# Down groups of a two-layer decoder trunk: another order of VectorE's work and of Pool's second weight sums at each group's opening

### Which function is being tuned?

```python
def swiglu(h, w_gate, w_up, w_down):
    return (jax.nn.silu(h @ w_gate) * (h @ w_up)) @ w_down
...
xp = xp + swiglu(rmsnorm(xp, norm_ffn[i]), w_gate[i], w_up[i], w_down[i])
xs = xs + swiglu(rmsnorm(xs, norm_ffn[i]), w_gate[i], w_up[i], w_down[i])
```

### Which lines change?

The steps of a group's opening are listed separately for TensorE (kind `dpm`) and for VectorE (kind `dpe`); TensorE's order of products stays what it was. VectorE has `d3` of pair 0 in the last up matrix, after that matrix's product 7. Then it takes the addition of product 5 first, then of product 1, then T2, T3, the additions of 3 and 6, then T4, and so on. Before, `d3`, T2, T3 and T4 all stood ahead of the first addition. Pool's sums for pair 1 stood in the last up matrix; now they stand behind product 2 of pair 0, and a wait for that product is added.

```diff
@@ -383,7 +383,7 @@
         def dsum(g, pr):
             def add():
                 if pr < 2:
-                    p.dhold[l, g, pr] = p.hold[pr] + p.hold[pr + 1]
+                    p.dhold[l, g, pr] = p.hold[pr] + p.hold[pr + 1] if pr == 0 else p.dhold[l, g, 1]
                 else:
                     p.dhold[l, g, pr] = (("dp", l, g, pr - 2, 6),)
                 p.step("ds", l, g, pr)
@@ -427,7 +427,7 @@
                 elif more and k == n - 2:
                     late = {4: shift(g, "a")}
                 elif more and k == n - 1:
-                    late = {1: dsum(g, 0), 5: dsum(g, 1)}
+                    late = {1: dsum(g, 0), 7: lambda g=g: p.step("d3", l, g, 0)}
                 matrix(mine[k], mine[k + 1] if k + 1 < n else None, early if k == 0 else {}, late, g and k == 0)
             if not more:
                 p.pools["G"] = [0, 1, 2, 3, 4, 5]
@@ -435,25 +435,33 @@
                     p.step("mem1")
                 sweep(("dn", l, g), nid, TL, 4, ws)
                 break
+            p.dhold[l, g, 1] = p.hold[1] + p.hold[2] + (("dp", l, g, 0, 2),)
             p.hold[0], p.hold[1], p.hold[2] = (("dp", l, g, 6, 6),), (("dp", l, g, 7, 6),), (("dp", l, g, 7, 6),)
             spread(g + 1)
             r = p.rot - 1
             p.rot = r
             home = {"A": (2 * ((r + 1) % 3), 6), "C": 2 * ((r + 2) % 3), "B": 2 * (r % 3)}
 
-            def dp(pr, i, g=g, home=home):
-                p.step("dp", l, g, pr, i)
+            def dp(pr, i, kind="dp", g=g, home=home):
+                p.step(kind, l, g, pr, i)
                 if i in (1, 5, 2):
                     ch = DCHAIN[i]
                     p.take(("dc", l, g, pr, ch), home["A"][pr % 2] if ch == "A" else home[ch], True)
                 if i == 4:
                     p.ends["wdw", l, g, pr] = (("dp", l, g, pr, 4), len(p.steps) - 1)
 
-            p.step("d3", l, g, 0)
-            p.step("tx", l, g, "b")
-            for i in (1, 5, 2, 3):
-                dp(0, i)
-            for pr in range(7):
+            for pr, i in ((0, 1), (0, 5), (0, 2), (0, 3), (0, 6), (1, 1), (0, 7), (1, 5), (0, 4), (1, 2), (1, 3)):
+                dp(pr, i, "dpm")
+                if (pr, i) in ((0, 2), (0, 6)):
+                    dsum(g, 1 if i == 2 else 2)()
+            for what in ((0, 5), (0, 1), "2", "3", (0, 3), (0, 6), "4", (0, 7), (0, 2), (1, 1), (1, 5), "d3", (0, 4), (1, 2), (1, 3)):
+                if what == "d3":
+                    p.step("d3", l, g, 1)
+                elif len(what) == 1:
+                    p.step("tx", l, g, "b", what)
+                else:
+                    p.step("dpe", l, g, *what)
+            for pr in range(1, 7):
                 dp(pr, 6)
                 if pr + 2 < 8:
                     dsum(g, pr + 2)()
@@ -1063,8 +1071,9 @@
                         for j in range(NB[l]):
                             i = e.matmul(banks[b0 + j][:, 0:n], lhsT=wt[:, k, :], rhs=(X7[l][k // 4][:, k % 4, n * j:n * j + n] if i_ == 7 else x[:, k, n * j:n * j + n]), start=i_ in OPENS and k == 0, stop=k == 7, skip_group_check=i_ not in OPENS)
                     done(i, "mm", ("mm", ("sp", w, l, f, i_)))
-                elif kind == "dp":
+                elif kind in ("dp", "dpm"):
                     _, l, g, pr, i_ = s
+                    s = ("dp", l, g, pr, i_)
                     (h0, h1), R, f0 = HV[l], RING[l], GROUPS[g][0]
                     key, chain = ("wdw", l, g, pr), ("dc", l, g, pr, DCHAIN[i_])
                     blocks = W(key, (4, 512))
@@ -1591,7 +1600,8 @@
                             q.wait_ge(("out", pe))
                             done(tt(RING[l][:, j + 1, a1:b1], silu_of(l, f, 1, 1), tmp[l][1], ALU.mult), "dve_out", ("prod", l, f, 1, 1))
                 elif kind == "tx":
-                    _, l, g, part = s
+                    _, l, g, part = s[:4]
+                    ops = s[4] if len(s) > 4 else "234"
                     (a0, b0), (a1, b1) = HV[l]
                     R, f0 = RING[l], GROUPS[g][0]
                     if part == "1":
@@ -1605,19 +1615,23 @@
                         for k in (r0, r0 + 1, 4 + r0, 5 + r0):
                             fed(q, l, f0 + k, 0)
                             fed(q, l, f0 + k, 1)
-                        q.wait_ge(("t1", l, g))
-                        done(tt(T2s[l][j], R[:, 4 + r0:6 + r0, a1:b1], T1s[l][:, r0:r0 + 2, :], ALU.subtract), "dve_tx", ("t2", l, g, part))
-                        done(tt(R[:, r0:r0 + 2, a1:b1], R[:, 4 + r0:6 + r0, a1:b1], R[:, r0:r0 + 2, a1:b1], ALU.subtract), "dve_tx", ("t3", l, g, part))
-                        q.wait_ge(("t2", l, g, part))
-                        done(tt(T4s[l][j], R[:, 4 + r0:6 + r0, a0:b0], T2s[l][j], ALU.subtract), "dve_tx", ("t4", l, g, part))
+                        if "2" in ops:
+                            q.wait_ge(("t1", l, g))
+                            done(tt(T2s[l][j], R[:, 4 + r0:6 + r0, a1:b1], T1s[l][:, r0:r0 + 2, :], ALU.subtract), "dve_tx", ("t2", l, g, part))
+                        if "3" in ops:
+                            done(tt(R[:, r0:r0 + 2, a1:b1], R[:, 4 + r0:6 + r0, a1:b1], R[:, r0:r0 + 2, a1:b1], ALU.subtract), "dve_tx", ("t3", l, g, part))
+                        if "4" in ops:
+                            q.wait_ge(("t2", l, g, part))
+                            done(tt(T4s[l][j], R[:, 4 + r0:6 + r0, a0:b0], T2s[l][j], ALU.subtract), "dve_tx", ("t4", l, g, part))
                 elif kind == "d3":
                     _, l, g, pr = s
                     blocks = W(("wdw", l, g, pr), (4, 512))
                     q.wait_ge(("w", ("wdw", l, g, pr)))
                     q.wait_ge(("ds", l, g, pr, "S1"))
                     done(tt(blocks[:, 2, :], blocks[:, 0, :], blocks[:, 2, :], ALU.subtract), "dve_d3", s)
-                elif kind == "dp":
+                elif kind in ("dp", "dpe"):
                     _, l, g, pr, i_ = s
+                    s = ("dp", l, g, pr, i_)
                     row, h = DBLOCK[i_]
                     a, b = HV[l][h]
                     chain = ("dc", l, g, pr, DCHAIN[i_])
```

### Where does the old version spend its time?

One profiled execution on the slowest core, in us unless ns is written; L12 is line 12 of the kernel. 1 busy time (PEld: TensorE's weight loads), 2 busy tenths in 40 slices (PEclk: granted clock), 3 DMA queues, 4 the chain that ended last, 5 costly groups with the idle time before them and its releaser, 6 DMA issues.

```text
span 2815.8 us, 55986 instructions; the slowest of 8 cores (2779.3 to 2815.8 us)
## 1 busy us (share of the span) xinstructions
PE 2662.4 (95%) x20836; PEld 1969.8 (70%) x20836; DVE 1781.2 (63%) x3053; ACT 512.6 (18%) x1364; POOL 684.2 (24%) x962
## 2 busy tenths in 40 slices
PE   4999999999999999999989989999999999999996
PEld 1556666687878778787856654568787877878783
DVE  1434433777677777767773556577767677776767
ACT  2222310310101101010143454331010110101013
POOL 0012301004031130403203666400403123040310
PEclk8989999999999999999999999999999999999999
DMA  8455648054444444444544542604444444444433
GB/s 198 102 91 83 106 54 143 6 89 74 83 75 83 76 76 78 74 80 76 80 101 85 101 77 35 122 12 86 77 84 69 83 76 76 80 74 81 76 61 128
DMA packets 80190, 232.87 MB, mean 83 GB/s; under 512 B 11488, under 2 KB 24352, under 8 KB 79904
## 3 DMA queue, kind: packets, MB, share of 16 engines
q0 software_dynamic: 61648, 204.79, 42.8%
q1 hardware_dynamic: 18272, 24.41, 2.9%
HBM read 424.80 MB, written 11.11 MB: 155 GB/s over the span
## 4 chain that ended last, share of the span: by engine, by line
PE 87%; DVE 5%; issue 3%; DMA 2%; ACT 1%; SPq 1%; DVEq 0%; POOL 0%; ACTq 0%; POOLq 0%
PE bank L1064 38%; PE bank L846 27%; PE bank L1116 18%; DVE sbe_rx L1337 2%; DMA sbe_rx<-xe 1%; DVE sbe_rc L1337 1%; PE bank L978 1%; ACT sbe_rc L1144 1%; DVE sbe_rx L1340 1%; DMA sbe_rk<-cmk 1%; SPq L1781 1%; DVE sbe_rb L1340 0%; PE bank L866 0%; ACT sbe_rn L1144 0%; DVE bank L1354 0%
## 5 line engine op out<-in xcount | busy, mean ns | idle before, releaser
L1337 DVE TENSOR_TENSOR sbe_rx<-sbe_rx,bank 128x544 f32<-128x544 f32 (+2 forms) x848 | 551.1, 655 | 255.1 <-PE bank L846 125.9
L1337 DVE TENSOR_TENSOR sbe_rc<-sbe_rc,bank 128x544 f32<-128x544 f32 (+3 forms) x552 | 382.9, 696 | 477.7 <-PE bank L1064 348.6
L1144 ACT ACTIVATE sbe_rc<-bank 128x544 f32<-128x544 f32 (+7 forms) x248 | 140.0, 567 | 1695.8 <-PE bank L1064 1112.8
L846 PE MATMUL bank<-sbe_ra,sbe_rs 128*128 128x364 bf16 (+2 forms) x2704 | 438.4, 319 | 9.7 <-ACT sbe_ra L1144 6.4
L846 PEld LDWEIGHTS bank<-sbe_ra,sbe_rs 128*128 128x128 bf16 x2704 | 262.0, 98 | 165.7 <-issue 26.2
L846 PE MATMUL bank<-sbe_rb,sbe_rs 128*128 128x364 bf16 (+1 forms) x1680 | 272.7, 318 | 0.2 <-issue 0.2
L1064 PE MATMUL bank<-sbe_ra,sbe_rc 128*128 128x272 bf16 x2016 | 254.1, 279 | 0.0
L1064 PE MATMUL bank<-sbe_rb,sbe_rc 128*128 128x272 bf16 x2016 | 254.1, 279 | 0.0
L846 PEld LDWEIGHTS bank<-sbe_rb,sbe_rs 128*128 128x128 bf16 x1680 | 161.4, 98 | 93.9 <-issue 4.7
L1064 PEld LDWEIGHTS bank<-sbe_ra,sbe_rc 128*128 128x128 bf16 x2016 | 197.3, 98 | 36.3
L1064 PEld LDWEIGHTS bank<-sbe_rb,sbe_rc 128*128 128x128 bf16 x2016 | 197.3, 98 | 36.3
(11 more groups left out here) (192 smaller groups left out, 3291.0 us busy)
## 6 DMA issues: line engine op xcount, KB each, us to landing
sbe_rs<-w_up POOLq DMA_DIRECT2D x77, 512.0 KB, 5.8
sbe_rs<-w_gate POOLq DMA_DIRECT2D x77, 512.0 KB, 6.2
sbe_rs<-w_down_pairs POOLq DMA_DIRECT2D x73, 512.0 KB, 6.4
sbe_rs<-conv_w_in POOLq DMA_DIRECT2D x37, 512.0 KB, 9.2
sbe_rs<-w_out_a POOLq DMA_DIRECT2D x32, 320.0 KB, 4.5
sbe_rs<-attn_w_in POOLq DMA_DIRECT2D x20, 512.0 KB, 6.9
sbe_rx<-xe SPq DMA_DIRECT2D x8, 728.0 KB, 18.4
y<-sbe_rx SPq DMA_DIRECT2D x8, 728.0 KB, 3.8
```

What stands on the lines that cost most here:

```text
L846: i = e.matmul(out, lhsT=lhs(k), rhs=rhs(k), start=k == 0, stop=k == n - 1)
L1144: return e.activation(out=out, in_=in_, func=func, **kw)
L1337: return e.tensor_tensor(out=out, in0=a, in1=b, op=op)
```

### What were the times without the change?

| | |
|---|---|
| time before, median of 3 runs | 2815.82 us |
| time of the profiled execution | 2817.4 us |
| its span on the slowest core | 2815.8 us |
| spans of all cores | 2779.3 to 2815.8 us |
| PE busy | 2662.4 us (95%) |
| DVE busy | 1781.2 us (63%) |
| ACT busy | 512.6 us (18%) |
| POOL busy | 684.2 us (24%) |
| share of PE in the chain that ended last | 87% |
| of it L1064 (gate and up products), L846, L1116 (down products) | 38%, 27%, 18% |

### Faster or slower?

Run time went down by 1.0%.

The kernel after the change took 2786.34 us (median of 4 runs, 2785.57 to 2788.68). Its ratio to the kernel before is 0.9897, with a 95% interval from 0.9873 to 0.9921: 1.0% faster. Times and ratios in this document leave out runs in which a die of the chip was disturbed. The span of the profiled execution fell from 2815.8 to 2784.5 us, 31.3 us.

A forecast was written before the change was run, and what follows sets the result against it. TensorE was taken as the bound, losing about 5.5 us at each of ten openings waiting for VectorE and at a lower clock. Saving about 4.3 us each, 43 us in all, gave 2815.8 to 2773 us, range 2760 to 2792 us.

The forecast's parts named there:

- the move of Pool's sums: Pool's second sums wait for the third product, freeing VectorE's last activation product: 1.52 us, neighbours about 0.72.
- TensorE stands still behind VectorE's queue: After a down group's third product TensorE waits 3.79 us for VectorE; ten openings, the wait's row totals 42.3 us.
- two additions ahead of the one that frees the fourth product: VectorE's queue before the change, said to hold four weight and activation sums and two additions ahead of that one.
- The clock: Behind each opening's stop the granted clock is 0.69 for 5.5 us, about 1.7 us more, saved in part or whole.
- The stop before the fourth product: Activation product ends near 647.1 us, addition near 647.8; fourth product follows the third, ending at 647.98, with nearly no stop.
- 1.8 to 3.8 us of idle time: Idle time saved per opening, after the part that Pool's moved sums may take back.
- about 4.3 us, ten times 43 us: Total saving per opening, idle time plus clock, and over ten openings: from 2815.8 to 2773 us.
- the two stops "of about 1 us": Would appear if the subtractions for products 6 and 7 each wait for a Pool sum, from 648.0 to 651.6.
- 0.41 us weight subtraction: Second block's subtraction on VectorE, moved up into VectorE's idle time, out of the fourth product's way.
- The other side: Pool and VectorE block each other, the stop is only cut up, clock still falls: about 2818 us; no separate chance given.

### Why was the prediction right in direction and too large in size?

**The main cause.** The kernel became 1.0% faster because VectorE adds product 5 to the result ahead of the three activation subtractions T2, T3, T4, and no longer behind them. TensorE's fourth product of a down group waits for that addition. Before, it stopped for 3.79 us in the first opening; with VectorE's new order alone (Pool's sums left where they were) the stop is 0.92 us and the kernel takes 2778.22 us, against 2787.58 us for the whole change and 2817.04 us for the kernel before, all on one chip. With the move of Pool's sums alone it takes 2818.97 us: no gain.

**What bounds the stretch.** The prediction said that TensorE stands still behind VectorE's queue at each of ten openings, and then gets a lower clock. The trace after bears this out: the ten openings with their groups became 32.1 us shorter, the whole gain. One reading was off without harm to the sum: it put two additions ahead of the one that frees the fourth product, and there was one. In the kernel before the fourth product starts at 651.77, behind the second of the additions that begin at 650.29.

**The clock.** It was counted with about 1.7 us per opening (a granted clock of 0.69 for 5.5 us). That term came back in full: before, slow matmuls cost about 18 us in the ten openings together, and after the change no matmul of the ten ran at the lower level, across stops of 1.0 us. With Pool's move alone the stop of 3.72 us stayed, and so did a clock of 0.68 behind it.

**The stop before the fourth product.** The last activation product was to end near 647.1 us, the addition near 647.8 us, with nearly no stop. In the trace after, where everything lies 1.54 us earlier, the product ends at 645.56 and the fourth product starts at 646.50, 0.21 us behind an unbroken run (a product's pace is 0.93 us). This was right.

**Where it failed: the size of the idle time saved.** The prediction took "1.8 to 3.8 us of idle time" per opening and with the clock "about 4.3 us, ten times 43 us". Measured is 29.5 us in all. The clock's part was right (1.8 us per opening). The idle time saved, counted from start to start of TensorE's products, was 1.4 us on average and 1.3 us in the first opening, less than the low end of the prediction and about half of the 2.6 us that its sum holds.

Two things went wrong. First, the two stops "of about 1 us" were named as a possibility, and the sum then took a value between none and both. Both came in each of the ten openings, because Pool's sums start at the end of the third product, just where T2 and T3 stand, and Pool has three of them in a row: T2 took 1.43 us and T3 1.67 us, in place of 0.71. Each stop reads 1.00 us as a wait, which counts from the modelled end of the product before, and adds 1.15 to 1.16 us to the distance between starts. Second, smaller delays were left out: 0.21 us before the fourth product, and 0.34 us in place of 0.21 before a later one, where products wait for additions that VectorE is late with. In the first opening the old stop of 3.79 us cost 3.95 us between starts; less 1.15, 1.16, 0.21 and 0.13 us, 1.3 us is left. With Pool's second sums cut to 8 columns, T2 and T3 took 0.72 us and the kernel 2772.78 us. So the forecast of 2773 us is about the time of this change without its collision.

**A step that was credited with a gain and had none.** The prediction booked the move of Pool's sums as help, since it frees VectorE's last activation product (1.52 us). It does free it (0.72 us), and the fourth product starts 0.9 us sooner than with VectorE's order alone. But the products behind it, 6 and 7, each stop for 1.00 us, where with VectorE's order alone product 6 stopped for 0.29 us and product 7 started only 0.2 us late. In the balance the move costs about 9 us (2787.58 against 2778.22 us). The 0.41 us weight subtraction moved into idle time was also taken as a help; with it back at the head of the opening the kernel takes 2786.95 us, against 2786.34 us. T2 waits for Pool's first sum either way.

**The other side.** That Pool and VectorE would block each other so long that the stop is only cut in pieces and the clock still falls was the stated way to no gain. The first half happened in part; the pieces read 1.0 to 1.1 us at most, and the clock did not fall behind any of them.

**Still open.** VectorE's new order has parts that no run takes apart: the addition of product 5 ahead of that of product 1, both ahead of the activation subtractions, T4 behind two more additions, and the early weight subtraction, which was moved back only together with Pool's sums. Why two of the ten long stops of the kernel before were followed by 24 slow matmuls and the other eight by 11 to 14 is not known either, though the stops were of about one length.

### What carries over to other kernels?

When the engine that bounds the kernel stops behind a queue of another, look first at whether the one result that it waits for can go to the head of that queue; here this took a delay of 3.95 us between starts to 1.1 us, or to 0.2 us with Pool's sums moved as well, and gave the clock back with it. Work of Pool that is moved off one operation of VectorE lands on others: list what VectorE does in the new place with both inputs in SBUF, and count each collision in full if the two are sure to meet, not by half. A change of two parts should be run in its parts, as one of them may eat what the other brings.

### What did the runs show of the hardware?

An operation of VectorE with both inputs in SBUF waits for a sum of Pool that is already running, about to its end: in the trace after, T2 started at 646.90 beside a Pool sum that ended at 647.75 and took 1.43 us, and without the wide Pool sums it took 0.72 us. A Pool sum that starts beside such an operation is longer in turn: 1.45 us in place of 1.15. Operations of VectorE with one input in PSUM take 0.71 to 0.72 us beside Pool as well as without it. The Trainium skill, on the page "SBUF — State Buffer", section "SBUF: two separate sides", states this as an exclusive lock on a port pair that VectorE and GpSimd share, taken by whichever starts first for its whole instruction, and names a VectorE operation with two SBUF inputs, against a GpSimd operation that reads SBUF, among those that need it. The traces here agree, with the numbers above.

Pool's sums on 8 columns took 0.20, 0.73 and 0.50 us; the last two are longer than the first though they do as much. They lie beside T2 and T3, and end at 649.18 and 649.83, just behind these (649.12 and 649.76). So the narrow sums also wait for VectorE.

The clock fell behind stops of 3.72 and 3.79 us and not in a stretch with two stops of 1.00 us. What decides it between these, no run here shows. Behind such a stop the lower level cost 1.2 to 2.7 us, about 18 us for ten stops, on top of the stop itself.
